# The second layer's modulation vectors are formed in the kernel's opening, by VectorE and GpSimd, not by TensorE in the gather stage

### What is the reference?

```python
D_MODEL, SEQ, CTX_LEN, DEPTH = 1024, 256, 256, 2

def modulate(x, gain, shift, scale):
    return rms_norm(x, gain) * (1.0 + scale) + shift

def adaln(cond, w, b):
    return jnp.split(jax.nn.silu(cond) @ w + b, 6, axis=-1)

...

def peer(h, w_q, sub_keys, u, v):
    B, T, D = h.shape
    q = (h @ w_q).reshape(B, T, PEER_HEADS, 2, PEER_QDIM // 2)
    s = jnp.einsum('bthpd,hpnd->bthpn', q, sub_keys).astype(jnp.float32)
    s1, i1 = lax.top_k(s[..., 0, :], PEER_TOPK)
    s2, i2 = lax.top_k(s[..., 1, :], PEER_TOPK)
    cand_s = (s1[..., :, None] + s2[..., None, :]).reshape(B, T, PEER_HEADS, PEER_TOPK * PEER_TOPK)
    cand_i = (i1[..., :, None] * PEER_KEYS + i2[..., None, :]).reshape(B, T, PEER_HEADS, PEER_TOPK * PEER_TOPK)
    top_s, pos = lax.top_k(cand_s, PEER_TOPK)
    idx = jnp.take_along_axis(cand_i, pos, axis=-1)
    gate = jax.nn.softmax(top_s, axis=-1)
    n_e = PEER_HEADS * PEER_TOPK
    nb = (B * T) // PEER_BLOCK

    ...

    def one_block(args):
        h_i, i_i, g_i = args
        act = jax.nn.gelu(jnp.einsum('td,ted->te', h_i, u[i_i]), approximate=False)
        return jnp.einsum('te,ted->td', (g_i * act).astype(h.dtype), v[i_i])
    return lax.map(one_block, (hb, ib, gb)).reshape(B, T, D)

def reference(x, c, ctx, c_ctx, mod_w, mod_b, norm1_g, norm2_g, ab_w_in, ab_w_out, na_q_norm, na_k_norm,
              na_rpb, ret_log_decay, swa_w_in, swa_w_out, swa_q_norm, swa_k_norm, swa_sink,
              peer_w_q, peer_sub_keys, peer_u, peer_v):
    S = x.shape[1]
    cos, sin = axial_rope(S, HEAD_DIM)
    x_lat, x_ctx = x, ctx
    for l in range(DEPTH):
        need_ctx = l < DEPTH - 1
        sh1, sc1, g1, sh2, sc2, g2 = [m[:, None, :] for m in adaln(c, mod_w[l], mod_b[l])]
        ch1, cs1, cg1, ch2, cs2, cg2 = adaln(c_ctx, mod_w[l], mod_b[l])
        hx = modulate(x_lat, norm1_g[l], sh1, sc1)
        hc = modulate(x_ctx, norm1_g[l], ch1, cs1)
        j = l // 2
        if l % 2 == 0:
            yx, yc = mixer_na_retention(hx, hc, ab_w_in[j], ab_w_out[j], na_q_norm[j], na_k_norm[j],
                                        na_rpb[j], ret_log_decay[j], cos, sin, need_ctx)
        else:
            yx, yc = mixer_window_gqa(hx, hc, swa_w_in[j], swa_w_out[j], swa_q_norm[j], swa_k_norm[j],
                                      swa_sink[j], cos, sin, need_ctx)
        x_lat = x_lat + g1 * yx
        hx2 = modulate(x_lat, norm2_g[l], sh2, sc2)
        x_lat = x_lat + g2 * peer(hx2, peer_w_q[l], peer_sub_keys[l], peer_u[l], peer_v[l])
        if need_ctx:
            x_ctx = x_ctx + cg1 * yc
            hc2 = modulate(x_ctx, norm2_g[l], ch2, cs2)
            x_ctx = x_ctx + cg2 * peer(hc2, peer_w_q[l], peer_sub_keys[l], peer_u[l], peer_v[l])
    return x_lat
```

### What does the change do?

Layer 1's 48 weight loads leave SyncE's ring. GpSimd issues them itself, in the opening, into five buffers that are free until the gathers begin, from the time that the first half of the first projection is done. Each load holds two groups of 128 rows (`k`) of one column block. For column blocks 0 to 3 VectorE multiplies each group by the conditioning value of its partition and adds it to a 128 x 512 sum, once for each of the two conditions (64 operations, spread over the 26 steps of the first projection by `EM_ADD`). For blocks 4 to 11 GpSimd does this for the latent condition alone, with one multiplication, and one addition from the second group on (120 operations), between its own loads. TensorE then adds a sum's partitions by multiplying it with a column of ones, 128 columns at a time (64 matmuls with one moving column), at the steps that `EM_SUM` names: three blocks in the projection, three in attention, three in the output projection, three in the router's first steps. VectorE adds the bias (`early_mod`). GpSimd's gathers, TensorE's next steps and VectorE wait for these sums. In the gather stage, the 25 steps of layer 1's `ada` are gone.

```diff
         def MR(l, b):
-            return VB[:, b % 2, 0:512] if l == 0 else AR[:, M0 + 2048 + 512 * (b % 2):M0 + 2560 + 512 * (b % 2)]
+            return VB[:, b % 2, 0:512]
 
         def MP(l, b):
-            return PS[:, 6 if l == 0 and b >= 4 else b % 2, :]
+            return PS[:, 6 if b >= 4 else b % 2, :]
 
         def MT(l):
-            return PS[:, 7 if l == 0 else 5, :]
+            return PS[:, 7, :]
+
+        EARLY_W = [UB[:, 4, :], UB[:, 5, :], UB[:, 6, :], VB[:, 5, :], VB[:, 6, :]]
+        NE = len(EARLY_W)
+
+        def early_w(n):
+            return EARLY_W[n % NE].rearrange("p (k n) -> p k n", k=2)
+
+        def early_acc(b, c):
+            return VB[:, c, 512:1024] if b % 2 == 0 else H2[:, 2, 512 * c:512 * c + 512]
+
+        def early_conds(b):
+            return (0, 1) if b < 4 else (0,)
+
+        def early_cols(b, j0, j1):
+            return PS[:, 5 if b < 3 else 7, 128 + 2 * j0:128 + 2 * j1].rearrange("p (j c) -> p j c", c=2)
...
-        for n in range(12):
-            group("mod", 1, 1, n, "K", [(mod_mm, 24 + 2 * n + 1), (mod_mm, 24 + 2 * n + 2)])
...
-                              ([1.0] * 12, 2 * S1 - 10, 2 * S1 + 86), ([1.8] + [3.4] * 24 + [1.0], 2 * S1 + 86, 3 * S1 + 18),
+                              ([1.0] * 12, 2 * S1 - 10, 2 * S1 + 86), ([1.8], 2 * S1 + 86, 3 * S1 + 18),
...
+        def paced(main, other, counts):
+
+            for s, _ in enumerate(main):
+                for _ in range(counts.get(s, 0)):
+                    next(other)
+                yield
...
+        EM_ADD = {s: 1 + (s % 4 == 3) for s in range(26)}
+        EM_SUM = [{9: 1, 15: 1, 22: 1}, {2: 1, 9: 1, 15: 1}, {4: 1, 7: 1, 10: 1}, {0: 1, 4: 1, 8: 1}]
...
+            def early_add(n):
+
+                b = n // 4
+                if n % 4 == 0:
+                    pool.wait_ge(em_mm, b - 1)
+                pool.wait_ge(em_in[n % NE], 16 * (n // NE + 1))
+                for k in range(n % 4 * 2, n % 4 * 2 + 2):
+                    acc, w = early_acc(b, 0), early_w(n)[:, k % 2, :]
+                    if k == 0:
+                        ins = nc.gpsimd.tensor_scalar(acc, w, SC[:, k, 0:1], None, ALU.mult)
+                    else:
+                        nc.gpsimd.tensor_scalar(w, w, SC[:, k, 0:1], None, ALU.mult).then_inc(em_prod, 1)
+                        pool.wait_ge(em_prod, 7 * (b - 4) + k)
+                        pool.wait_ge(em_sum[0], 8 * b + k)
+                        ins = nc.gpsimd.tensor_tensor(acc, w, acc, ALU.add)
+                    ins.then_inc(em_sum[0], 1)
+
+            pool.wait_ge(setup_sc, 1)
+            pool.wait_ge(pr_half, 1)
+            for n in range(48 + NE):
+                if n - NE >= 16:
+                    early_add(n - NE)
+                if n >= 48:
+                    continue
+                if n >= NE:
+                    for c in early_conds((n - NE) // 4):
+                        pool.wait_ge(em_sum[c], 2 * (n - NE + 1))
+                b, k = n // 4, n % 4
+                nc.gpsimd.dma_start(early_w(n), a["mod_w"][1][256 * k:256 * k + 256, b * BLK:(b + 1) * BLK].rearrange("(k p) n -> p k n", p=P))\
+                  .then_inc(em_in[n % NE], 16)
+            pool.wait_ge(em_sum[0], 96)
+            pool.wait_ge(em_mm, 12)
             pool.wait_ge(rt_m, HEADS0)
...
+            def early_sums():
+
+                for b in range(12):
+                    if b == 0:
+                        pe.wait_ge(em_one, 1)
+                    if b == 6:
+                        pe.wait_ge(row_ev, ROW[0, "g2"] + 1)
+                        pe.wait_ge(mc_done, 2)
+                    for c in early_conds(b):
+                        pe.wait_ge(em_sum[c], 8 * (b + 1))
+                    for c in early_conds(b):
+                        for j in range(4 * b, 4 * b + 4):
+                            mm = nc.tensor.matmul(early_cols(b, j, j + 1)[:, 0, c:c + 1], early_acc(b, c)[:, j % 4 * P:(j % 4 + 1) * P],
+                                                  ones[:, :], start=True, stop=True)
+                    mm.then_inc(em_mm, 1)
+                    yield
...
+                if n == 0:
+                    pe.wait_ge(em_ev, 1)
...
+                pe.wait_ge(mc_done, 3)
...
-            for _ in chain(ada(0, range(4)), norm1(0), proj(0), beside(chain(attn(0), ret0()), ada(0, range(4, 12))), outp(0)):
+            sums_ = early_sums()
+            for _ in chain(ada(0, range(4)), norm1(0), paced(proj(0), sums_, EM_SUM[0]),
+                           paced(beside(chain(attn(0), ret0()), ada(0, range(4, 12))), sums_, EM_SUM[1]), paced(outp(0), sums_, EM_SUM[2])):
                 pass
-            rest = ready(0, prep(0))
+            first = prep(0)
+            for s in range(READY[0]):
+                next(first)
+                for _ in range(EM_SUM[3].get(s, 0)):
+                    next(sums_)
+            rest = first
             gathers(0, 4, chain(rest, norm1(1), proj(1), attn(1), ret(1), outp(1), prep(1),
-                                row_g2(1), ada(1, range(12)), norm1(2), proj(2), norm1(3), proj(3), attn(EARLY), rows2()))
+                                row_g2(1), norm1(2), proj(2), norm1(3), proj(3), attn(EARLY), rows2()))
...
+                v.wait_ge(mod_tr, 12)
+                early_mod(3, 6)
...
+            def early_adds():
+
+                for b in range(4):
+                    if b >= 2:
+                        v.wait_ge(em_mm, b - 1)
+                    for k in range(KC):
+                        n = 4 * b + k // 2
+                        if k % 2 == 0:
+                            v.wait_ge(em_in[n % NE], 16 * (n // NE + 1))
+                        for c in early_conds(b):
+                            acc, w = early_acc(b, c), early_w(n)[:, k % 2, :]
+                            if k == 0:
+                                ins = nc.vector.tensor_scalar(acc, w, SC[:, k, c:c + 1], None, ALU.mult)
+                            else:
+                                v.wait_ge(em_sum[c], 8 * b + k)
+                                ins = nc.vector.scalar_tensor_tensor(out=acc, in0=w, scalar=SC[:, k, c:c + 1], in1=acc,
+                                                                     op0=ALU.mult, op1=ALU.add)
+                            ins.then_inc(em_sum[c], 1)
+                        yield
+
+            def early_mod(b0, b1):
+
+                v.wait_ge(em_mm, b1)
+                for lo, hi, nc_ in ((max(b0, 0), min(b1, 4), 2), (max(b0, 4), min(b1, 12), 1)):
+                    if lo >= hi:
+                        continue
+                    j0, j1 = 4 * lo, 4 * hi
+                    ins = nc.vector.tensor_tensor(MC[1][:, j0:j1, 0:nc_], early_cols(b0, j0, j1)[:, :, 0:nc_],
+                                                  VC[:, 48 + j0:48 + j1].unsqueeze(2).broadcast_to([P, j1 - j0, nc_]), ALU.add)
+                    if (lo, hi) != (0, 3):
+                        link(ins)
+                if b0 == 0:
+                    ins.then_inc(em_ev, 1)
+                    return
+                at, gn, n = (8, 104, 2) if b0 == 3 else (32, 120, 1)
+                ins = nc.vector.scalar_tensor_tensor(out=MC[1][:, at:at + 8, 0:n], in0=MC[1][:, at:at + 8, 0:n], scalar=1.0,
+                                                     in1=VC[:, gn:gn + 8].unsqueeze(2).broadcast_to([P, 8, n]), op0=ALU.add, op1=ALU.mult)
+                if b0 == 6:
+                    ins.then_inc(mc_done, 1)
...
+                if p == 0:
+                    early_mod(6, 12)
...
-            for _ in chain(n0, proj(0), beside(chain(attn(0), ret0()), ada(0, range(4, 12))), outp(0)):
+            adds = early_adds()
+            for _ in chain(n0, paced(proj(0), adds, EM_ADD)):
+                pass
+            early_mod(0, 3)
+            for _ in chain(beside(chain(attn(0), ret0()), ada(0, range(4, 12))), outp(0)):
```

More of the change, by code:

```diff
@@ L175, in backbone @@
         nst = sb("unit_stats", [P, 2, 3, 8])
+        ones = sb("ones", [P, 1])
         TOPV = sb("top_vals", [P, 3, 16, TOPK])
@@ L266, in backbone @@
         held = sem("held")
+        em_in = [sem(f"em_in{i}") for i in range(5)]
+        em_sum, em_mm, em_ev, em_one = [sem(f"em_sum{c}") for c in range(2)], sem("em_mm"), sem("em_ev"), sem("em_one")
+        em_prod = sem("em_prod")
         pq_mm, pq_ev, ps_mm, tp_done = sem("pq_mm"), sem("pq_ev"), sem("ps_mm"), sem("tp_done")
@@ L502, in v_gather @@
                 gather(a[f"peer_v{l}"], idx_turned[:, s // PAIR % 3, c:c + 1], v_buffer(v_place(s)[0]), v_in[v_place(s)[0]])
+            nc.gpsimd.memset(ones[:, :], 1.0).then_inc(em_one, 1)
             nc.gpsimd.memset(SC[:, :, :], 0.0).then_inc(sc_zero, 1)
             nc.gpsimd.memset(spread_w[:, :, :], 0.0).then_inc(sw_zero, 1)
+            def early_add(n):
[28 more added lines that the diff above has]
+            pool.wait_ge(em_mm, 12)
             pool.wait_ge(rt_m, HEADS0)
@@ L539, in ada @@
                 yield
+            def early_sums():
```

(5 more changed lines are left out.)

### Where does the old version spend its time?

The page is one execution under the profiler, slowest core; times in us unless marked ns, Lnnn a source line. Parts: engine busy times, 40 slices in busy tenths (PEclk is TensorE's granted clock), DMA queues, the critical chain, the costliest instruction groups (busy, mean ns, idle before and its releaser), DMA issues.

```text
span 2797.9 us, 23237 instructions
## 1 busy us (share of the span) xinstructions
PE 1933.4 (69%) x7346; PEld 817.9 (29%) x7346; DVE 1686.5 (60%) x4224; ACT 390.1 (14%) x801; POOL 1691.6 (60%) x1542
## 2 busy tenths in 40 slices
PE   7999757877778766565665665777647875556556
PEld 3456622223433422221211211224432441111111
DVE  2334886767887765765444756533697875556640
ACT  1122121012221200010111111111112210001100
POOL 0000467776677777767655776771267767767775
PEclk9999879898779978887777887678768887786678
DMA  6473889999999999999999999993699999999998
GB/s 228 161 246 106 300 304 406 406 406 404 351 329 377 399 404 373 364 371 369 402 403 403 368 392 354 356 363 127 237 342 400 361 389 357 373 368 347 367 386 316
DMA packets 316617, 959.08 MB, mean 343 GB/s; under 512 B 30144, under 2 KB 65104, under 8 KB 316112
## 3 DMA queue, kind: packets, MB, share of 16 engines
q0 software_dynamic: 221184, 805.40, 75.3%
q1 hardware_dynamic: 91152, 144.25, 14.8%
q10 hardware_dynamic: 4160, 7.95, 0.8%
HBM read 956.43 MB, written 1.05 MB: 342 GB/s over the span
## 4 chain that ended last, share of the span: by engine, by line
POOL 32%; PE 20%; issue 16%; DMA 15%; DVE 12%; another core or an unknown queue 4%; ACT 1%; SPq 0%; POOLq 0%; ACTq 0%; DVEq 0%
POOL u_rows L474 16%; POOL v_rows L474 14%; DMA v_rows<-in_peer_v,idx_turned 10%; PE ps L949 6%; DVE u_rows L1809 5%; PE ps L621 4%; DMA u_rows<-in_peer_u,idx 3%; PE ps L864 1%; PE ps L521 1%; DMA wring<-in_mod_w 1%; PE ps L659 1%; POOL resid L474 1%; PE ps L925 1%; PE ps L677 1%
## 5 line engine op out<-in xcount | busy, mean ns | idle before, releaser
L474 POOL DMA_INDIRECT u_rows<-in_peer_u,idx x768 | 855.6, 1114 | 709.2 <-DVE idx L1738 375.5
L1809 DVE CUSTOM_DVE_ANT_0 u_rows<-u_rows,h 128x1024 f32<-128x1024 f32 x768 | 928.6, 1224 | 533.5 <-DMA u_rows<-in_peer_u,idx 491.4
L949 PE MATMUL ps<-v_rows,spread_w 128*32 128x512 f32 x2636 | 856.3, 777 | 536.4 <-DMA v_rows<-in_peer_v,idx_turned 454.8
L474 POOL DMA_INDIRECT v_rows<-in_peer_v,idx_turned x659 | 720.5, 1093 | 338.6 <-issue 177.7
L949 PEld LDWEIGHTS ps<-v_rows,spread_w 128*32 128x32 f32 x2636 | 167.6, 128 | 1077.5 <-issue 1062.7
L621 PE MATMUL ps<-wring,arena 128*128 128x512 f32 x528 | 244.1, 610 | 12.2 <-DVE arena L1320 8.2
L925 PE MATMUL ps<-arena,wring 128*128 128x256 f32 (+1 forms) x1024 | 204.0, 360 | 4.4 <-ACT arena L1175 2.7
L925 PEld LDWEIGHTS ps<-arena,wring 128*128 128x128 f32 x1024 | 175.6, 216 | 56.3 <-issue 36.4
L621 PEld LDWEIGHTS ps<-wring,arena 128*128 128x128 f32 x528 | 98.4, 195 | 161.4 <-issue 147.8
L521 PE MATMUL ps<-table,arena 128*128 128x128 f32 x432 | 81.6, 317 | 79.9 <-ACT arena L1000 33.9
L532 PE MATMUL ps<-wring,silu_c 128*32 128x512 f32 x384 | 105.9, 755 | 13.1 <-DMA wring<-in_mod_w 13.0
(11 more groups left out here) (221 smaller groups left out, 1908.0 us busy)
## 6 DMA issues: line engine op xcount, KB each, us to landing
wring<-in_mod_w SPq DMA_DIRECT2D x96, 512.0 KB
wring<-in_peer_w_q SPq DMA_DIRECT2D x64, 512.0 KB
wring<-in_ab_w_in SPq DMA_DIRECT2D x56, 512.0 KB
u_rows<-in_peer_u,idx POOLq DMA_INDIRECT x768
wring<-in_swa_w_in SPq DMA_DIRECT2D x24, 512.0 KB
v_rows<-in_peer_v,idx_turned POOLq DMA_INDIRECT x659
wring<-in_ab_w_out SPq DMA_DIRECT2D x16, 512.0 KB
wring<-in_swa_w_out SPq DMA_DIRECT2D x16, 512.0 KB
```

What stands on the lines that cost most here:

```text
L474: nc.gpsimd.indirect_dma_start(out=rows, out_offset=None, in_=table, in_offset=bass.IndirectOffsetOnAxis(ap=index, axis=0)).then_inc(lande ...
L949: mm = nc.tensor.matmul(PS[32 * q:32 * q + 32, 6 + e, :], spread_w[:, s // PAIR % 2, 32 * c:32 * c + 32], v_buffer(v_place(x)[0])[:, e * 5 ...
L1809: nc.vector.tensor_tensor_reduce(UB[:, slot % NU, :], UB[:, slot % NU, :], H2[:, g // 8 % 3, :], 1.0, 0.0, ALU.mult, ALU.add, av_[:, 0, g ...
```

### What were the times without the change?

| | before |
|---|---|
| median time of 3 runs | 2795.7 us (2794.06 to 2809.12) |
| profiled execution | 2799.8 us, span 2797.9 us |
| busy share of the span: PE, DVE, ACT, POOL | 69%, 60%, 14%, 60% |
| DMA | 959.08 MB, mean 343 GB/s |
| bytes of the gathers' queue, of SyncE's and ScalarE's loads | 805.40 MB, 144.25 MB and 7.95 MB |
| the chain that ended last | POOL 32%, PE 20%, issue 16%, DMA 15%, DVE 12% |
| `in_mod_w` loads of both layers | 96 of 512 KB |
| L532, matmuls of both layers' modulation | 105.9 us busy, 384 matmuls |

### Faster or slower?

Run time went up by 2.1%.

The changed kernel takes 2863.2 us (median of 10 runs, 2841.1 to 2890.7) where the kernel before took 2801.6 us beside it (10 runs): a ratio of 1.0212, with a 95% interval of 1.0177 to 1.0246. The change makes the kernel about 2% slower. The profiled execution took 2884.3 us, 21 us above the median; its stages show where the time lies, and the size of a cost is taken from the ratios.

What follows compares the result with a forecast made beforehand. The prediction took the DMA engines, full at 402 GB/s, to set the pace during layer 1's modulation, with GpSimd's issue the limit afterwards. Sum: 2795.7 - 45 (gather stage) + 22 (later first gather) = 2773 us, range 2749 to 2798 us.

Steps and rivals of the forecast that it cites:

- the gain: Gather stage: about 45 us given back, not the full 63 us, because GpSimd's issue becomes the limit.
- the delay before the first gather: Opening: the first gather, at 282.95 us before, was taken to come 22 us later, with the delays overlapping.
- the price of a block: GpSimd in the opening: 17 to 21 us a block, estimated from a memset's passes and load issues of about 1 us.
- The blocks were forecast: GpSimd's eight blocks in the opening: start near 135 us, after VectorE's four, and end between 271 and 303 us.
- GpSimd's issue took over as the limit: Gather stage: GpSimd's issue replaces the full DMA engines as limit, at 70 gathers in 100 us instead of 54.
- VectorE's price: First projection, ending near 134 us: 64 VectorE operations of about 0.69 us, 44 us, with just enough room.
- TensorE's was half: Opening: TensorE's 64 small matmuls cost 8.4 us, from eight like them taking 1.05 us.
- VectorE's delay: First projection: VectorE's added operations delay TensorE by 3 us.
- The way to the other side: Opening: GpSimd needs 26 us a block beside a busy VectorE, first gather 65 us late, about 2815 us in all.
- All of slower: Whole kernel: slower by over 0.5%, chance 0.12.

### Why was the prediction wrong?

The forecast was 2773 us, 45 us given back in the gather stage against 22 us of delay before the first gather. The kernel became 2% slower (ratio 1.0212, 1.0177 to 1.0246): the gain came nearly as forecast, and the delay was 112.0 us.

**The main cause is GpSimd's arithmetic in the opening.** Eight column blocks on GpSimd take 26.3 us each (149.71 to 176.00 us for the first), and what comes next waits for them: GpSimd's own gathers, TensorE's output projection and router steps, and VectorE's last addition of the bias. The first gather moved from 283.0 to 395.0 us. With GpSimd's 120 operations cut to one column, and every load, wait and signal kept, it came at 329.8 us and the time fell from 1.0212 to 1.0039 of the kernel before, that is by 1.7 of the 2.1 points. In that run TensorE's clock was also low for a shorter time, 20 us instead of 90, so the 1.7 points hold a part of the clock's cost.

**The step that failed: the delay before the first gather, first of all the price of a block.** The prediction put a block, eight multiplications, seven additions and four load issues, at 17 to 21 us. The price was worked out from a memset, as two and three passes of 0.45 us, 0.9 us for a multiplication and 1.35 us for an addition of 512 columns. The addition measured 1.26 us; the multiplication measured 1.56 us, dearer than the addition with its two tensors, because each column of it costs about 2.5 ns (1.56, 0.93 and 0.28 us for 512, 256 and 1 columns). The constant in place of a value of each partition changes it to 1.51 us only. A memset's time doesn't give it. The Trainium skill, page "GPSIMD Engine Reference", section "4.1 Engine selection", says that on GpSimd two-input operations are about twice as slow as on VectorE and that "1-input is roughly line-rate". The addition agrees (1.26 us against VectorE's 0.69 us); the multiplication does not: VectorE's `tensor_scalar` on the same shape takes 0.48 us, GpSimd's 3.3 times that.

**From there to 112 us.** The blocks were forecast to run from 135 to 303 us at the latest and ran from 149.7 to 391.2 us. Of these 88 us, 42 are the price (eight times 26.3 instead of 21 us), 15 the later start, and 32 are two waits, 6.50 and 25.07 us, that the prediction did not have at all: GpSimd has two sum buffers, and TensorE reads a finished sum only at its fixed step. The sum of the third of GpSimd's blocks ended at 227.4 us and was read at 285.2 us, in the output projection. That the waits hang on TensorE is shown by a run with half the columns in two of the later blocks, in which the clock rose earlier: TensorE's mixer, from the first attention to the first retention product, took 66.0 us, GpSimd waited 10.0 us, and the first gather came 39.0 us earlier than in the changed kernel, 21.6 us of them from the shorter wait.

**TensorE was late for a reason that the prediction did not have either.** Its mixer took 91.7 us instead of 51.1 us, because the granted clock stood at 0.50 (1.2 GHz) from 150 to 240 us, where it had been at 1.00 (2.4 GHz) before in all but the few us around the first retention product. The fall came just behind a 3.18 us idle of TensorE. That idle is not needed for a fall: with it filled by 16 matmuls the clock fell all the same, 16 us later, with TensorE busy without a gap. Nor are the small sums: with 12 of the 64 left the clock fell too, behind waits of TensorE for its weights. With the loads at an eighth of their bytes and VectorE's additions on one column (and GpSimd's too) it stayed at 1.00 in the mixer's first 45 us, behind an idle of 1.05 us, and the first gather came at 301.4 us, 28.4 us earlier than with GpSimd's operations cut alone. So the loads and VectorE's additions bring about most of what is left of the delay in these profiles, through TensorE's waits for its own weights (4 us in the projection and 5 us in the mixer, with one column for GpSimd) and through the clock. What lowers the clock, the loads, VectorE's work, the idle or the mix of matmuls, is open; each clock reading is from one profile, and the low stretch lasted from 20 to 90 us where TensorE's work in the mixer was the same.

What these two bring in time is open too. With the loads and VectorE's additions made small the kernel came to 0.9966 of the kernel before (0.9928 to 1.0005), 0.7 points under the 1.0039 with GpSimd's operations cut alone; with 12 small sums in place of 64, and these loads and additions whole, it came to 0.9980 (0.9947 to 1.0013), though its first gather was only 5.7 us earlier. Both profiles have a gather stage 12 to 14 us shorter than with GpSimd's operations cut alone, and neither edit touches that stage.

**The gain was right.** Forecast 45 us, measured 39.4 us from layer 0's first gather to layer 1's (1713.3 to 1673.9 us), 32 to 44 us in the four other kernels that kept the loads and TensorE's sums whole, 52 and 54 us in the other two; these are single profiles. The DMA engines moved 354 to 376 GB/s instead of 402, GpSimd's waits for TensorE fell from 42.1 to 0.6 us in 200 us, and GpSimd's issue took over as the limit, as forecast. It is less than the opening's cost even without GpSimd's arithmetic, 46.8 us: then the kernel is at 1.0039.

**VectorE's price was right, TensorE's was half of what the sums need.** VectorE's additions took 0.68 us each (four in 2.73 us), forecast 0.69. The 64 sums were put at 8.4 us, from a row of eight that takes 1.05 us. The profile shows each sum as two rows, 128 in all; sixteen rows take 1.84 us and eight 0.95 us at the full clock, about 15 us together. TensorE's first attention started 14.2 us later: 5.5 us are sums by then, and of the rest 3 us had been forecast, as VectorE's delay.

**The way to the other side was named**, 26 us a block, a first gather 65 us late and 2815 us. The block was 26.3 us, but the reason given for it, a busy VectorE, was not the reason: nearly all multiplications took the 1.56 us, with VectorE busy beside them for 11 to 15 of 50 us. The later start and GpSimd's waits for TensorE made the rest of the 112 us. All of slower had been given 12 in 100. The profile also has 12 us more in layer 1's gather stage, which the change doesn't touch; the runs don't explain it, and the ratio of the medians holds it only as far as it recurs.

### What carries over to other kernels?

A job moved to an engine that "does nothing there" has to be priced with that engine's own rows for that very operation and shape; where the profile has none, measure one operation before building the schedule on it, since 1.56 us taken for 0.9 made 42 of the 90 us by which the first gather missed its forecast. An idle engine whose first real task opens the longest stage is not free: its last microsecond of extra work delays everything behind. Where a producer with two buffers feeds a consumer that reads at fixed steps, follow each buffer's release through the schedule, for a late reader costs the producer as slow work does (here 32 us beside the 42).

### What did the runs show of the hardware?

On GpSimd a multiplication of 128 x 512 by one value of each partition took 1.56 us and an addition of two such tiles 1.26 us, almost always, in stretches where VectorE was busy for 11.2 of 50 us; issuing a load of 512 KB took it 0.76 us with 0.30 us ahead of it. TensorE's clock fell to 0.50 in a stretch where TensorE was busy for all of it (10.00 of 10 us), and, once the gap was filled, with no idle in the 25 us ahead of it: a full busy share in the profile doesn't tell that the granted clock is up. The cost shows in the matmuls themselves: eight rows of the modulation's matmuls took 1.94 us at 0.50 and 1.06 us at 1.00.

A few multiplications took up to 2.53 us. In the changed kernel's opening the four of 2.50 us and more ran beside VectorE's operations on 1024 columns, and VectorE's own slowed down with them. One such pair in the changed kernel, and the same VectorE addition with GpSimd's operations on one column:

```profile
310.65 2.53 POOL L545 TENSOR_SCALAR u_rows<-u_rows,silu_c 128x512 f32<-128x512 f32 x1
309.58 2.17 DVE L1788 TENSOR_TENSOR h<-h,v_rows 128x1024 f32<-128x1024 f32 x1
...
294.18 1.22 DVE L1788 TENSOR_TENSOR h<-h,v_rows 128x1024 f32<-128x1024 f32 x1
```

The addition took 2.17 us beside GpSimd and 1.22 us without. For GpSimd's four multiplications it comes to about 4 us (an estimate, 0.95 us each above 1.56), so it doesn't change the account.
